# Further slots of an expert in blocks of 32 on four column groups

**Profile.** The page is one execution under the profiler, slowest core; times in us unless marked ns, Lnnn a source line. Parts: engine busy times, 40 slices in busy tenths (PEclk is TensorE's granted clock), DMA queues, the critical chain, the costliest instruction groups (busy, mean ns, idle before and its releaser), DMA issues.

```text
span 1750.3 us, 21418 instructions
## 1 busy us (share of the span) xinstructions
PE 1504.7 (86%) x8256; PEld 1209.1 (69%) x8256; DVE 1116.6 (64%) x1351; ACT 703.6 (40%) x633; POOL 259.3 (15%) x322
## 2 busy tenths in 40 slices
PE   6999999779589999998899868997895999999870
PEld 5786878657368777774499856886564777777630
DVE  3436542526488888884579976325264988888627
ACT  4323122412267766760322222124023776777501
POOL 0100110001102221123100111100011121122106
PEclk9999999989699999999899989999897999999985
DMA  8612150480479999996642110206714899999822
GB/s 311 226 51 74 52 200 25 179 349 21 165 267 356 344 340 357 350 363 231 188 128 97 49 62 24 99 25 234 295 64 145 304 344 351 350 348 354 322 97 105
DMA packets 108225, 360.92 MB, mean 206 GB/s; under 512 B 12603, under 2 KB 42331, under 8 KB 91233
## 3 DMA queue, kind: packets, MB, share of 16 engines
q1 hardware_dynamic: 86784, 308.43, 48.8%
q0 software_dynamic: 17808, 47.63, 7.5%
q10 hardware_dynamic: 3553, 3.73, 0.7%
HBM read 343.59 MB, written 33.04 MB: 215 GB/s over the span
## 4 chain that ended last, share of the span: by engine, by line
PE 41%; DVE 24%; DMA 17%; issue 8%; ACT 6%; POOL 2%; ACTq 1%; SPq 0%; DVEq 0%; POOLq 0%
PE ps L589 14%; DMA raw<-in_w_gate_dram 13%; DVE wlo L1842 8%; PE ps L606 7%; ACT whi L1419 3%; PE ps L1118 3%; PE ps L982 3%; DVE xlo L1617 3%; PE ps L622 3%; DVE wlo L1614 2%; DVE arena L2136 2%; PE ps L838 2%; PE ps L860 2%; DVE gb L2136 2%; PE ps L813 1%
## 5 line engine op out<-in xcount | busy, mean ns | idle before, releaser
L1842 DVE TENSOR_TENSOR wlo<-raw,whi 128x2048 fp32r<-128x2048 f32 x192 | 435.5, 2286 | 92.6 <-ACT whi L1419 92.4
L1419 ACT ACTIVATE whi<-raw 128x2048 fp32r<-128x2048 f32 x192 | 366.5, 1915 | 158.3 <-DMA raw<-in_w_down_dram 98.7
L982 PE MATMUL ps<-whi,xhi 128*128 128x512 f32 x768 | 292.4, 408 | 35.7 <-issue 17.2
L982 PE MATMUL ps<-wlo,xhi 128*128 128x512 f32 x768 | 286.3, 400 | 0.0
L982 PE MATMUL ps<-whi,xlo 128*128 128x512 f32 x768 | 285.6, 399 | 0.0
L982 PEld LDWEIGHTS ps<-whi,xhi 128*128 128x128 f32 x768 | 145.0, 192 | 72.9 <-issue 43.1
L982 PEld LDWEIGHTS ps<-wlo,xhi 128*128 128x128 f32 x768 | 146.9, 191 | 34.8
L982 PEld LDWEIGHTS ps<-whi,xlo 128*128 128x128 f32 x768 | 147.5, 192 | 33.2
L589 PE MATMUL ps<-whi,xhi 128*128 128x512 f32 (+1 forms) x464 | 152.9, 412 | 10.5 <-DVE wlo L1614 6.7
L1617 DVE TENSOR_TENSOR xlo<-ps,xhi 128x1024 fp32r<-128x1024 f32 (+2 forms) x112 | 109.5, 979 | 79.1 <-ACT xhi L1248 35.1
L1614 DVE TENSOR_TENSOR wlo<-raw,whi 128x2048 fp32r<-128x2048 f32 x48 | 108.8, 2286 | 60.6 <-ACT whi L1244 60.5
(11 more groups left out here) (333 smaller groups left out, 2114.1 us busy)
## 6 DMA issues: line engine op xcount, KB each, us to landing
raw<-in_w_gate_dram SPq DMA_DIRECT2D x66, 1024.0 KB, 8.6
raw<-in_w_up_dram SPq DMA_DIRECT2D x66, 1024.0 KB, 7.4
raw<-in_w_down_dram SPq DMA_DIRECT2D x66, 1024.0 KB, 6.9
raw<-in_cache_mem_k_dram SPq DMA_DIRECT2D x16, 1024.0 KB, 5.3
raw<-in_cache_mem_v_dram SPq DMA_DIRECT2D x16, 1024.0 KB, 8.7
raw<-in_w_k_dram SPq DMA_DIRECT2D x8, 1024.0 KB, 10.3
raw<-in_w_v_dram SPq DMA_DIRECT2D x8, 1024.0 KB, 10.5
raw<-in_w_q_dram SPq DMA_DIRECT2D x8, 1024.0 KB, 5.1
```

Of the source, the lines that this page charges most:

```text
L982: mm = pe.matmul(ps[:, bank + half, :], x[:, k, :], w[s][:, at:at + 512], start=(k == 0 and n == 0), stop=(k == 2 * k_unit - 1 and n == 2))
L1419: act.activation(whi[s % RING][:, :], raw[r % RING][:, :], ACT.Copy).then_inc(sig("hi_made"), 1)
L1842: dve.tensor_tensor(wlo[s % RING][:, :], raw[r % RING][:, :], whi[s % RING][:, :].bitcast(F32), ALU.subtract).then_inc(sig("lo_made"), 1)
```

**Old kernel.**

- median of three runs: 1747.91 us
- the profiled execution, its span: 1752.0 us, 1750.3 us
- busy: TensorE, VectorE, ScalarE, GpSimd: 1504.7, 1116.6, 703.6, 259.3 us
- mean granted TensorE clock: 0.936
- loads of halves of gate weights: 66 of 1024 KB, median 8.6 us to landing
- chain that ended last: PE 41%, DVE 24%, DMA 17%, issue 8%, ACT 6%

**Reference program.**

```python
g_sel = argmax(g_logits)                  # 1 of 4 groups
top_v, top_i = top_k(e_logits[g_sel], 2)  # 2 of its 4 experts
gates = one_hot(g_sel*4 + top_i) * softmax(top_v) * g_prob[g_sel]
hid = silu(x @ w_gate[e]) * (x @ w_up[e]) * gates   # 1024 -> 512, 16 experts
y = sum over e of hid @ w_down[e]                   # 512 -> 1024
h = layer_norm(alpha * h + y)
```

**Patch.** A further block has 32 slots in place of 128, so an expert's 129th to 160th tokens are one block. The gate, up and down products put four parts of the work on four groups of 32 columns of TensorE: for gate and up, four parts of the contraction, which eight small products with a stacked identity (`stacked`) then add up and bring into columns; for down, four parts of the output channels. The block's result rows are scattered to DRAM as the experts' are, four pieces of 256 channels for each token, and the combine weights them; the share that was added to `h` goes. The first block's list is made and its rows are gathered while the last two experts run, in both layers; the table of every block's expert is made after expert 12. The down weights of a block land in buffers of `whi`. Buffers for result rows need no zeros now, so the zero fill of 4352 KB goes. The weights of the combine (`rw`) are no longer masked by the rank.

```diff
@@ -59,8 +59,9 @@
     EPS = 1e-5
     QSCALE = HD ** -0.5
     SLOTS = P
-    LEVELS = -(-TOK // SLOTS) - 1
-    FURTHER = 2 * TOK // SLOTS
+    BLK = 32
+    LEVELS = -(-(TOK - SLOTS) // BLK)
+    FURTHER = 2 * LEVELS
...
         def again_slot(l, unit):
-            return raw[(MOE_RAW[l] + 6 * EXPERTS + unit % 4) % RING]
+            if unit < 4:
+                return raw[(MOE_RAW[l] + 6 * EXPERTS + unit) % RING][:, :]
+            return whi_rows[(MOE_SPL[l] + 6 * EXPERTS + unit - 8) % RING][:, :]
...
                             if k == 2:
-                                sp.wait_ge(again(l, "used"), 2 + q + 6 * i)
+                                if isinstance(i, int):
+                                    sp.wait_ge(sig("split_used"), MOE_SPL[l] + 6 * EXPERTS - 3 + q)
                             elif isinstance(i, int):
                                 wait_release(sp, i_raw + 2 * k + q)
                             elif k == q == 0:
                                 sp.wait_ge(again(l, "used"), 1 + 6 * i)
                             src = w[q][bass.ds(e, 1)].rearrange("a p k n -> (a p) k n")
-                            sp.dma_start(again_slot(l, 2 * k + q)[:, :].rearrange("p (k n) -> p k n", k=src.shape[1]), src).then_inc(again(l, f"landed{q}"), 16)
+                            sp.dma_start(again_slot(l, 2 * k + q).rearrange("p (k n) -> p k n", k=src.shape[1]), src).then_inc(again(l, f"landed{k}"), 16)
...
+            def find_further(l, i):
+                pe.wait_ge(again(l, "hit"), 1 + i)
+                if isinstance(i, int):
+                    pe.wait_ge(sig(f"tok{l}"), past(f"tok{l}") + EXPERTS)
+                else:
+                    pe.wait_ge(again(l, "tok"), i)
+                for t in range(TILES):
+                    mm = pe.matmul(ps[:, 7, 0:3], hit[0][:, t, :], tok3[0][:, t, :], start=(t == 0), stop=False)
+                mm = pe.matmul(ps[:, 7, 0:3], ones[:, :], nobody[:, :], start=False, stop=True)
+                mm.then_inc(again(l, "tok_mm"), 1)
+            def further_columns(l, i):
+                pe.wait_ge(again(l, "gathered"), 16 + 16 * i)
+                if isinstance(i, int):
+                    pe.wait_ge(sig(f"xg{l}_lo"), past(f"xg{l}_lo") + EXPERTS)
+                else:
+                    pe.wait_ge(again(l, "copied"), i)
+                rows_ = BLK if isinstance(i, int) else P
+                for k in range(KC):
+                    mm = pe.transpose(pair_chunks(C_)[:, k, 0:rows_], unit_rows(xg[0][0:rows_, :], k), ident[0:rows_, 0:rows_])
+                mm.then_inc(again(l, "tr"), 1)
...
+                    if c == EXPERTS - 2:
+                        find_further(l, 0)
+                    if c == EXPERTS - 1:
+                        further_columns(l, 0)
...
+                    pe.wait_ge(again(l, "copied"), 1 + i)
+                    for part in range(2):
+                        pe.wait_ge(again(l, f"landed{part}"), 32 + 32 * i)
+                        for q in range(2):
+                            for g in range(4):
+                                mm = pe.matmul(ps[head_rows(g), part, :], rowsT[:, 4 * q + g, :],
+                                               again_slot(l, 2 * part + q)[:, 512 * g:512 * g + 512],
+                                               start=(q == 0), stop=(q == 1), skip_group_check=True)
+                            mm.then_inc(again(l, "used"), 1)
+                    pe.wait_ge(again(l, "silu"), 1 + 2 * i)
+                    pe.wait_ge(again(l, "hid"), 1 + 2 * i)
+                    for part, sums in enumerate((silu, hid)):
+                        for k in range(4):
+                            at = (4 * part + k) * BLK
+                            mm = pe.matmul(ps[:, 6, at:at + BLK], sums[:, k * P:(k + 1) * P], stacked[:, :], start=True, stop=True)
                     mm.then_inc(again(l, "tr"), 1)
...
-                    for part in range(2):
-                        for q in range(2):
-                            pe.wait_ge(again(l, f"landed{q}"), 32 + 48 * i)
-                            for kk in range(4):
-                                mm = pe.matmul(ps[:, part, :], rowsT[:, 4 * q + kk, :], again_slot(l, 2 * part + q)[:, 512 * kk:512 * kk + 512],
-                                               start=(q == 0 and kk == 0), stop=(q == 1 and kk == 3))
-                            mm.then_inc(again(l, "used"), 1)
...
+                    pe.wait_ge(again(l, "hid"), 2 + 2 * i)
+                    pe.wait_ge(again(l, "landed2"), 32 + 32 * i)
                     for q in range(2):
-                        pe.wait_ge(again(l, f"landed{q}"), 48 + 48 * i)
                         for kk in range(2):
-                            for half in range(2):
-                                at = 1024 * kk + 512 * half
-                                mm = pe.matmul(ps[:, 2 + half, :], hidT[:, 2 * q + kk, :], again_slot(l, 4 + q)[:, at:at + 512],
-                                               start=(q == 0 and kk == 0), stop=(q == 1 and kk == 1))
+                            for g in range(4):
+                                at = 1024 * kk + 256 * g
+                                mm = pe.matmul(ps[head_rows(g), 2, 0:256], hidT[:, 2 * q + kk, :], again_slot(l, 4 + q)[:, at:at + 256],
+                                               start=(q == 0 and kk == 0), stop=(q == 1 and kk == 1), skip_group_check=True)
                         mm.then_inc(again(l, "used"), 1)
...
-                        for half in range(2):
-                            for y in (y_hi, y_lo):
-                                mm = pe.matmul(ps[0:m, 2 * (t % 2) + half, :].rearrange("p (k n) -> p k n", k=2),
-                                               hitT[:, t // 2, P * (t % 2):P * (t % 2) + m], y[:, 2 * half:2 * half + 2, :],
-                                               start=y is y_hi, stop=y is y_lo)
-                        mm.then_inc(again(l, "share_mm"), 1)
...
+                    pe.wait_ge(again(l, "y"), 1 + i)
...
-                    act.activation(silu, ps[:, 0, :], ACT.Silu).then_inc(again(l, "silu"), 1)
+                    act.activation(silu, ps[:, 0, :], ACT.Copy).then_inc(again(l, "silu"), 1)
+                    act.wait_ge(again(l, "tr"), 2 + 2 * i)
+                    act.activation(siluT, ps[:, 6, 0:4 * BLK].rearrange("p (k n) -> p k n", k=4), ACT.Silu).then_inc(again(l, "silu"), 1)
                     act.wait_ge(again(l, "used"), 7 + 6 * i)
-                    act.activation(y_hi, pair_flat(B_).rearrange("p (k n) -> p k n", k=4), ACT.Copy).then_inc(again(l, "y_hi"), 1)
+                    if not isinstance(i, int):
+                        act.wait_ge(again(l, "stored"), 16 * i)
+                    act.activation(y_groups, ps[:, 2, 0:D // 4], ACT.Copy).then_inc(again(l, "y"), 1)
...
+                    if c == EXPERTS - 2:
+                        further_hits(l, 0, link)
...
+                    if c == EXPERTS - 2:
+                        further_tokens(l, 0, link)
+                    if c == EXPERTS - 1:
+                        further_copy(l, 0)
...
+                owners_of_blocks(l)
...
+                link(dve.tensor_tensor(first_block, upto_block, first_block, ALU.subtract))
+                further_owner(l, 0, link)
+            def owners_of_blocks(l):
+                table = [1, FURTHER, EXPERTS]
+                link(dve.tensor_tensor(passed, upto_block[0:1, :].unsqueeze(1).to_broadcast(table),
+                                       iota[0:1, 0:FURTHER].unsqueeze(2).to_broadcast(table), ALU.is_le))
+                with nc.allow_low_precision(reason="whole numbers up to 16"):
+                    link(dve.tensor_reduce(block_expert, passed, AX, ALU.add))
+                dve.tensor_copy(blocks[:, :], upto_block[0:1, EXPERTS - 1:EXPERTS]).then_inc(sig(f"listed{l}"), 1)
+            def further_owner(l, i, then):
+                number = iota[:, i:i + 1] if isinstance(i, int) else iota[:, bass.ds(i, 1)]
+                then(dve.tensor_scalar(is_own, first_block, number, None, ALU.is_le))
+                then(dve.scalar_tensor_tensor(is_own, upto_block, number, is_own, ALU.is_gt, ALU.mult))
+            def further_hits(l, i, then):
+                if not isinstance(i, int):
+                    further_owner(l, i, then)
+                number = iota[:, i:i + 1] if isinstance(i, int) else iota[:, bass.ds(i, 1)]
+                expert = is_own.unsqueeze(1).to_broadcast([P, TILES, EXPERTS])
+                then(dve.scalar_tensor_tensor(part_own, first_block, number, is_own, ALU.subtract, ALU.mult))
+                then(dve.tensor_reduce(own_first, part_own, AX, ALU.add))
+                then(dve.tensor_scalar(own_first, own_first, -float(BLK), float(SLOTS), ALU.mult, ALU.add))
+                then(dve.tensor_tensor(own, rank[:, :, :], expert, ALU.mult))
+                then(dve.tensor_reduce(own_rank, own, AX, ALU.add))
```

(131 more changed lines are left out.)

59 lines of the change are left out of this document (9 added, 50 removed).

**Forecast.** The prediction took the end of layer 1 to be a serial chain with nothing to hide the further block. From 1747.9 us it took 30 saved there and added 7 for VectorE: about 1725 us, between 1714 and 1738.

**After the run.** Faster: a run takes 1.3% less time than it did.

The changed kernel took 1725.9 us in the median of four runs (1722.97 to 1733.2), the kernel before 1750.18 us in the median of four beside it: a ratio of 0.9867, with a 95% interval from 0.984 to 0.9893, which is 19 to 28 us less. The profiled execution took 1724.34 us, its span is 1722.5 us, with a granted TensorE clock of 0.938 in the mean.

The account below looks back on a forecast made before the run.

Parts of the forecast that it names:

- the one forecast: End of layer 1: nothing hides the further block on one core; shortening it and listing early saves about 30 us.
- the first term: End of layer 1: the combine starts near 1676 us in place of 1705.92, about 30 us saved.
- the size of the products: Further block, layer 1: gate and up products take about 2.2 to 3 us, down products about 1.1.
- a row that counts 16: Profile row used for scaling: 16 products of 128x256 on four groups of 32 columns took 1.07 us.
- The fetch behind the scatter: End of layer 1: the combine's first fetch, now behind the scattered store, adds about 6 us.
- the scatter: End of layer 1: the scattered store of the block's result, with its issue, adds about 4 us.
- the small steps between the products: Further block, layer 1: copies, eight small products, SiLU and multiplication add about 4 us.
- The first product: End of layer 1: the block's products start near 1659.3 us, where those of the listing started before.
- The second term: Last experts, both layers: small VectorE operations, marks and table cost 3 to 4 us a layer, 7 together.
- The zero fill: Early in layer 0: removing the zero fill counted as nothing.
- The other side: Expert over 160 rows: a second block loads, lists and gathers in series, 45 us more, about 1768; slower overall 0.06.

**Why the prediction was right, and where its terms were off.**

The forecast was 1725 us (1714 to 1738): 30 us saved at the end of layer 1, less 7 us that VectorE would lose in the last experts. The median is 1725.9 us. Both terms were too large, in opposite senses, and that they came out within 1 us of the median is partly luck: the trace shows 26.3 us saved and a cost of about 2 us.

**The main cause is the one forecast:** the further block at the end of layer 1 (the products for the tokens that an expert has beyond its 128th) got shorter, with nothing beside it that could hide it. From the last expert's hidden product to the combine the trace shows 59.31 us before and 33.00 after. With the block left out altogether the kernels took 1716.0 us (before) and 1711.9 us (after), so the block cost about 34 us and costs about 14: 20 of the 24 us between the medians. The other 4 us, by which the two kernels differ without the block, have no cause shown.

**The largest single part is the four column groups at once.** With the 16 gate and up products put on one group, as narrow and as many as before, they took 13.89 us in place of 3.64 at the full clock, and the kernel 1733.5 us in place of 1725.9. Width alone brings nothing: a record of 512 columns took 0.43 us on 32 columns of the array as on 128. The Trainium skill's page "TensorEngine Tiling (Array Packing)", in "Key Properties" and "Theoretical Speedup", says that tiles work independently and that four of 32 columns bring up to a factor of four; this case's 13.89 / 3.64 = 3.8 agrees. The kernel before took 16.44 us for its gate and up products, 2.6 us more than one group at full clock, since its first 4.7 us of them ran at a granted clock of 0.50.

**The list and the gather in the last two experts are the second part.** They shortened the way from the last expert's copied rows to the first product from 10.28 to 1.16 us. With list and gather put back behind the last expert the stretch to the combine grew by 8.5 us: 6.7 us of waiting, and 2.0 us of slower products, at a granted clock of 0.51 in their first 4.2 us, after TensorE had been idle for 4.65 us. The median rose by 3.0 us only, within the overlap of the intervals; in layer 0 the early list costs some of what it saves in layer 1, as shown below.

**The early load of the down weights is what the fast products need.** With that load put back behind the gate products, the down products waited for it and the stretch grew by 3.2 us. The forecast gave it no term. How much of the 5.2 us less in the down products is due to their column groups was not tried by itself.

**The step of the first term that failed is the size of the products.** The forecast said about 2.2 to 3 us for gate and up and 1.1 us for down; they took 3.64 and 1.93. It took a row that counts 16 as 16 products of 256 columns; these are records, and the trace has two for each of these products of 32-bit floats: the 16 products of gate and up stand in it as 32. Counted in records, 32 of 512 columns are at most 4 x 1.07 = 4.3 us and 32 of 256 at most 2.1, which holds both. The fetch behind the scatter was forecast well (about 6 us; from the landed scatter at 1671.05 us to the combine it took 6.3), and so were the scatter (about 4, taken 3.5) and the small steps between the products (about 4, taken 3.5). The first product came 13.6 us after the last hidden product, where the forecast had 12.7. Its own terms, added up from 1659.3 us, give a combine at 1676.6 to 1677.4 us and not 1676, so 28.5 to 29.3 us saved and not 30. The saving came to 26.3.

**The second term was wrong in kind.** The forecast charged 3 to 4 us in each layer for the small operations on VectorE in the last experts. The step from expert 14 to 15 did grow, by 2.7 us in layer 0 and 1.6 us in layer 1. But the forecast left out what the change takes from VectorE: the step after the first expert, where the blocks are listed, fell from 23.45 to 22.13 us in both layers. From the first hidden product to the last one the experts of layer 0 took 0.4 us more, those of layer 1 1.0 us less. That is within the spread: in the five traces with the early list the experts of layer 1 took between 290.7 and 296.4 us, in the kernel before 294.3.

What the early list does cost lies in layer 0, on a path that the forecast did not have. The load of the memory rows now waits for the copy of the block's rows, and the next loads of weights stand behind it in the same queue. They are issued about 6 us later and run beside the last expert's scatter. The timeline before, and then after (memory rows, weights, last scatter, first addition of the combine):

```profile
774.65 0.37 SPq L561 DMA_DIRECT2D arena<-in_mem_prompt_dram  x1
775.28 10.01 SPq L493 DMA_DIRECT2D raw<-in_w_k_dram  x4
...
794.93 0.99 POOL L2353 DMA_INDIRECT expert_rows<-arena,indices  x1 [0.52 <-issue]
...
805.56 1.28 DVE L2087 SCALAR_TENSOR_TENSOR h<-arena,rw,h 128x1024 f32<-128x1024 f32 x1 [19.91 <-DMA arena<-expert_rows]
```

```profile
781.08 0.37 SPq L566 DMA_DIRECT2D arena<-in_mem_prompt_dram  x1
781.51 2.34 SPq L497 DMA_DIRECT2D raw<-in_w_k_dram  x4
...
791.69 1.00 POOL L2391 DMA_INDIRECT expert_rows<-arena,indices  x1 [0.52 <-issue]
...
805.90 1.28 DVE L2106 SCALAR_TENSOR_TENSOR h<-arena,rw,h 128x1024 f32<-128x1024 f32 x1 [22.02 <-DMA arena<-expert_rows]
```

From the issue of that scatter to the first fetch behind it were 4.0 us and are 8.9; all transfers in that time came to 53 GB/s before and to 244 after. From the last hidden product to the first addition were 24.32 us and are 25.90; the other four traces with the early list have 25.3 to 25.9. With list, gather and that load as before, and the rest as changed, it was 23.15 us, and the scatter took 4.8; the kernel before without its block has 22.90. So the early list costs about 2 us there. TensorE also resumes later, 7.5 us after the copy of the last expert's rows in place of 4.7. It does not wait for the memory rows, which had landed 12 us before; the profile names no releaser. In all eight traces a transfer of 16 KB in the instruction queue starts 2.5 to 2.9 us before TensorE resumes; whether that is what it waits for was not tried.

Of the 28.6 us by which the combine starts sooner in the two traces, 1.3 were there before layer 1's first hidden product. That much is no evidence: the end of the stage before, the last norm ahead of layer 1's experts, came between 1308.2 and 1312.2 us in the traces of the changed kernel and its variants, and at 1310.4 us in the kernel before.

**The zero fill** was counted as nothing. The traces show no lasting gain: the kernel after was 2.49 us ahead at 233 us, before the fill had begun, and 1.28 us ahead at 441 us.

**The other side,** a second block at about 45 us more (1770 us by the forecast's own numbers, not the 1768 it gave), did not occur: 66 loads of gate halves, 64 of them the experts', are one block of 32 slots.

**What to carry to other kernels.**

In this kernel a few rows that need a whole product's weights were bound by the products' length, not by their width. In such a place split the contraction or the output into four and put the parts on the four column groups, and have weights, rows and lists there beforehand, since products four times as fast meet the next wait at once. Before a duration is scaled from a row, count whether the row counts products or records. Where an engine gets new small work, write down also what the same change takes from it. Where a load gets a new wait, look at what stands behind it in its queue and at what those transfers will then run beside.

**What the runs showed of the hardware.**

- The four column groups ran at once even where the first group's two products (four records) stood wholly ahead of the next group's: 3.65 us of full clock, as with the groups in turn. With four products (eight records) of one group in a row, the down products came to 4.5 us of full clock in place of 1.93.
- A record of 512 columns took 0.43 us at full clock with 32 columns of weights as with 128.
- TensorE resumed at either level of its clock (a granted clock of 1.00 is 2.4 GHz, 0.50 is 1.2 GHz) after much the same pause. After 2.2 us of idle the gate and up products ran at 1.00 throughout in the changed kernel; after 2.2 us, with the products of one group put one after the other, they fell to a mean of 0.62 from 0.9 us on. After 4.65 us of idle, with list and gather behind the last expert, they ran at 0.51 for 4.2 us; after 3.69 us, with the down weights loaded late, the down products ran at 0.50 to their end. Each time that is 1.7 to 2 us, where gate, up and down products took 5.6 us in all.
- A scatter of 128 rows of an expert took 4.0 us until the fetch behind it was issued where all transfers in that time came to 53 GB/s, and 8.9 us where they came to 244, loads of weights among them.
